# Four partial sums of squares on TensorE instead of two, and two modulation slices moved behind the sum, in the layer norms of a flow-matching trunk

## The chip, the cores and the metric

One core of a Trainium2 chip runs the whole program in one launch. The metric is the device time of that launch in microseconds, the median of several runs.

## What is computed

The reference is one inference step of a trunk of two layers for two groups of tokens, a context of 128 and a denoising step of 256, 384 tokens in all. A layer is an FFN, a mixer (a convolution module in layer 0, a bidirectional DeltaNet in layer 1) and a second FFN. After each of the six comes a layer norm, and the convolution module has one of its own: seven layer norms. The modulation `m` is a product of the condition with a large weight, `w_mod`.

```python
def layer_norm(x, g, b):
    xc = xf - jnp.mean(xf, -1, keepdims=True)
    var = jnp.mean(xc * xc, -1, keepdims=True)
    y = xc * lax.rsqrt(var + LN_EPS) * g.astype(jnp.float32) + b.astype(jnp.float32)
...
def adaln_params(cond, w_mod_l, b_mod_l):
    m = jax.nn.silu(cond) @ w_mod_l + b_mod_l
...
def run_trunk(...):
    for l in range(DEPTH):
        y = swiglu_ffn(modulate(x, m, 0), ffn_w_in[l, 0], ffn_w_out[l, 0])
        x = layer_norm(DEEPNORM_ALPHA * x + 0.5 * m[:, :, 2] * y, ln_g[l, 0], ln_b[l, 0])
        h = modulate(x, m, 1)
        ...                                  # conv_module or deltanet_mixer, then layer_norm
        y = swiglu_ffn(modulate(x, m, 2), ffn_w_in[l, 1], ffn_w_out[l, 1])
        x = layer_norm(DEEPNORM_ALPHA * x + 0.5 * m[:, :, 8] * y, ln_g[l, 2], ln_b[l, 2])
```

## The kernel before

Activations lie transposed: 1024 features are KC = 8 chunks of 128 partitions, the 384 tokens are the free dimension. Every weight product is done in three passes of split operands (`h_hi`, `h_lo`, `w_hi`, `w_lo`, lines 1468 to 1470). Weights come in units of 128 x 1024 through SyncE's queue into a ring of four (`w_raw`); ScalarE writes `w_hi` (L713) and VectorE `w_lo` (L963). The six stages are called s = 0 to 5 here: 0, 2, 3, 5 are FFNs, 1 is the convolution module and 4 the DeltaNet.

The order of work on each engine is written out by hand, and semaphores tie the engines together. Around a layer norm it is this.

- VectorE (`deviation`, L1013) subtracts the mean from the 8 chunks of `r` (L1017). ScalarE squares each chunk (L723), the first four into `square`, the last four into `h_full`, and counts them on `squared`.
- The eight squares are added pairwise: GpSimd (`sum_squares`, L589) adds the squares 0+1, 2+3 and then the two results (L595, counted on `sum_g`), VectorE does the same with 4 to 7 (L1023, `sum_v`). TensorE then multiplies the two remaining sums by `mean_w`, a 128 x 128 matrix of 1/1024 (L1507), which sums over the partitions and leaves the variance in a PSUM bank. I call each of these products a sum matmul; in float32 each is two instructions in the trace.
- ScalarE takes the root (L725, after loading its table), VectorE the reciprocal (L1027). Before that reciprocal VectorE also runs `meanwhile`: four tiny operations on the modulation and one weight unit (L963). Then VectorE scales the chunks (L1446) and modulates them into `h_full` (L1009), ScalarE makes `h_hi` (L717), GpSimd `h_lo` (L587), and chunk by chunk TensorE's first two units of the next stage start (`units_of_input`).
- TensorE fills the norm with other work (`variance`, L1497). In six of the seven norms (all but that of stage 5) it multiplies a group of `w_mod`, in eight slices k = 0 to 7 of four products (`mod_slice`, L1531): slices 0 to 3 (`BEFORE_NORM = 4`) beside the squares, 4 to 7 behind the sum matmuls. It then waits for the reciprocal and issues ten products of no use (`keep_warm`, L1495, 20 instructions in the trace), and only then the next stage's first products. In the norms of s = 0, 1, 2 and in that of the convolution module a second group of `w_mod` is multiplied one slice per chunk inside `units_of_input`; in those of s = 3 and 4 there is none.

A slice is 512 KB and has four buffers (`mod_raw[:, k % 4]`). SyncE may load slice k only when slice k - 4 has been multiplied, which `load_mod` waits for; the loads of the first group's slices 4 to 7, then of the second group, then of weight units stand in SyncE's one queue in that order (`load_norm_slices`, L441):

```python
                sp.wait_ge(mod_used, KC * i + (KC * g0 + k - 3))
                src = w_mod[g0 // 9, k * P:(k + 1) * P, ds(i * D + g0 % 9 * D, D)]
                sp.dma_start(mod_raw[:, k % 4], src).then_inc(mod_in[k % 4], 16)
```

Of the kernel before, what the change touches and what calls it, by code (L numbers as in the profile page):

```python
# [8 lines left out]
ALU = mybir.AluOpType  # L9
# [4 lines left out]
KC = D // P  # L14
# [4 lines left out]
T = TP + TS  # L19
# [37 lines left out]
def program(nc, x_prompt, x_sample, state_delta, c, c_ctx, w_mod, b_mod, ln_g, ln_b, ffn_w_in, ffn_w_out,  # L57
# [5 lines left out]
    with ctx:  # L63
# [23 lines left out]
        mean_w = sb("mean_w", [P, P])  # L87
# [118 lines left out]
        mean_ps, var_ps = bank[4], bank[5]  # L206
# [39 lines left out]
        sum_g = sem("sum_g")  # L246
# [120 lines left out]


        squares_at = [square[:, n] for n in range(4)] + [h_full[:, n] for n in range(4)]
        ADDS = ((0, 1), (2, 3), (0, 2))  # L370

        DN_CONSTS = 18 + 6 * UPPER
        SUM_ORDER = [*range(H, 2 * H), *range(H)]
# [28 lines left out]
        mod_glu = range(mod_in_chunk[1], mod_conv_chunk)  # L402
        mod_conv = range(mod_conv_chunk, mod_conv_chunk + MOD_IN_CONV_NORM)
        BEFORE_NORM = 4
        TABLES = (3, 4, 0, 1, 2)

        def early_raw(n):
# [159 lines left out]
        def _(pool):  # L567
# [19 lines left out]
                    pool.tensor_tensor(h_lo[:, o], h_full[:, o % 4], h_hi[:, o].bitcast(F32), ALU.subtract).then_inc(h_lo_ready, 1)  # L587

            def sum_squares(norm):  # L589
                for j, (a, b) in enumerate(ADDS):  # L590
                    if j < 2:
                        pool.wait_ge(squared, KC * norm + 2 * j + 2)
                    else:
                        pool.wait_ge(sum_g, 3 * norm + 2)
                    pool.tensor_tensor(squares_at[a], squares_at[a], squares_at[b], ALU.add).then_inc(sum_g, 1)  # L595

            def conv_on_pool():

# [361 lines left out]
        def _(dve):  # L960
# [52 lines left out]
            def deviation(norm, src, mean_there, count, meanwhile=None):  # L1013

                dve.wait_ge(mean_there, count)
                for o in range(KC):
                    dve.tensor_tensor(src[:, o], src[:, o], mean_ps[:, 0:T], ALU.subtract).then_inc(centred, 1)  # L1017
                for j, (a, b) in enumerate(ADDS):
                    if j < 2:
                        dve.wait_ge(squared, KC * norm + 2 * j + 6)  # L1020
                    else:
                        dve.wait_ge(sum_v, 3 * norm + 2)
                    dve.tensor_tensor(squares_at[4 + a], squares_at[4 + a], squares_at[4 + b], ALU.add).then_inc(sum_v, 1)  # L1023
                if meanwhile is not None:
                    meanwhile()
                dve.wait_ge(dev_ready, norm + 1)
                dve.reciprocal(rstd[:, :], rstd[:, :]).then_inc(rstd_ready, 1)  # L1027
                dve.wait_ge(rstd_ready, norm + 1)
# [436 lines left out]
        def _(pe):  # L1465
# [25 lines left out]
            def keep_warm(n):  # L1491


                for _ in range(n):
                    pe.matmul(bank[7][:, 0:P], mean_w[:, :], ident[:, :], start=True, stop=True)  # L1495

            def variance(norm, beside=()):  # L1497

                for o in range(KC):
                    pe.wait_ge(squared, KC * norm + o + 1)  # L1500
                    if o < BEFORE_NORM and beside:
                        mod_slice(beside[0], 0, o)
                    else:
                        keep_warm(1)
                for j, done in enumerate((sum_g, sum_v)):
                    pe.wait_ge(done, 3 * norm + 3)
                    mm = pe.matmul(var_ps[:, 0:T], mean_w[:, :], squares_at[4 * j], start=(j == 0), stop=(j == 1))  # L1507
                mm.then_inc(var_added, 1)
                for g in beside[:1]:
                    for k in range(BEFORE_NORM, KC):  # L1510
                        mod_slice(g, 0, k)
                if not beside:
                    keep_warm(2)
                pe.wait_ge(dev_ready, norm + 1)
                if not beside:
                    keep_warm(10)
                pe.wait_ge(rstd_ready, norm + 1)
                keep_warm(10)
# [424 lines left out]
```

## Time and profile before

| | before |
|---|---|
| median of 3 runs | 1929.6 us (1928.3 to 1929.68) |
| profiled execution, its own time | 1936.26 us |
| its span, first to last instruction | 1934.3 us |
| mean granted TensorE clock | 0.972 of full speed |
| TensorE matmul busy | 1816.0 us (94%) |
| VectorE busy | 1032.5 us (53%) |
| ScalarE busy | 774.4 us (40%) |
| GpSimd busy | 303.1 us (16%) |
| DMA | 254.12 MB, mean 131 GB/s |

The profile gives for each engine the union of its instructions' times. L-numbers are lines of the kernel. In its timeline consecutive instructions of one kind are merged into a row with a count, and brackets show how long the engine sat idle before the row and what ended that. Matmul records have modelled ends and overlap at their ends.

### The profile page before, as it was taken

The page shows a single profiled execution, that of the slowest core. Times are in us where ns is not written, and L with a number is a line of the kernel's source. Part 1 is how long each engine was busy: PE and PEld are TensorE (multiplying, and loading weights), DVE is VectorE, ACT ScalarE, POOL GpSimd, SP SyncE. Part 2 cuts the span into 40 slices and gives each one's busy share as a digit, 9 for nine tenths or more (in the row PEclk, how much of TensorE's full clock was granted, in tenths as well). Part 3 has the DMA queues.
Part 4 walks back from the last instruction along what each step waited for, and adds up shares of the span by engine and source line. Part 5 has one row for each costly group of instructions (what it writes and reads, how often), then busy time and mean ns, then how long its engine had stood idle before and what let it go on. Part 6 is the DMA issues. An engine that isn't in the chain of part 4 may idle for free.

```text
span 1934.3 us, 30387 instructions
## 1 busy us (share of the span) xinstructions
PE 1816.0 (94%) x11079; PEld 1667.9 (86%) x11079; DVE 1032.5 (53%) x1740; ACT 774.4 (40%) x1198; POOL 303.1 (16%) x357
## 2 busy tenths in 40 slices
PE   5999999897799999999999998899899998999998
PEld 3899999686578999988999997888788866999997
DVE  4433444899683344455444448766545547443444
ACT  2333333556343344234444335454434434444422
POOL 2000001666330000012000004000222223000001
PEclk8999999998899999999999999999899989999999
DMA  9764444754556443456443445422000034344440
GB/s 321 233 214 118 125 131 146 248 190 120 173 183 212 130 123 116 140 168 193 130 129 117 139 136 145 130 55 66 9 11 11 11 98 123 111 128 130 132 126 36
DMA packets 369961, 254.12 MB, mean 131 GB/s; under 512 B 9716, under 2 KB 350308, under 8 KB 369892
## 3 DMA queue, kind: packets, MB, share of 16 engines
q1 hardware_dynamic: 369104, 252.89, 42.9%
q8 instruction: 42, 0.69, 0.1%
q10 hardware_dynamic: 787, 0.32, 0.1%
q14 instruction: 28, 0.22, 0.0%
HBM read 250.55 MB, written 2.62 MB: 131 GB/s over the span
## 4 chain that ended last, share of the span: by engine, by line
PE 78%; DVE 13%; issue 3%; ACT 2%; DMA 1%; SPq 1%; POOL 1%; DVEq 0%; ACTq 0%
PE bank L1468 22%; PE bank L1470 22%; PE bank L1469 22%; DVE conv L1059 2%; PE bank L1531 2%; DVE tap_odd L1059 2%; DVE w_lo L963 1%; SPq L458 1%; DMA mod_raw<-in_w_mod 1%; PE bank L1739 1%; DVE h_full L1009 1%; DVE rstd L1027 1%; PE bank L1495 1%; PE bank L1673 1%; PE bank L1696 1%
## 5 line engine op out<-in xcount | busy, mean ns | idle before, releaser
L1468 PE MATMUL bank<-h_hi,w_hi 128*128 128x384 f32 x1920 | 656.0, 342 | 11.1 <-POOL h_lo L587 10.5
L1470 PE MATMUL bank<-h_hi,w_lo 128*128 128x384 f32 x1920 | 645.5, 336 | 0.0
L1469 PE MATMUL bank<-h_lo,w_hi 128*128 128x384 f32 x1920 | 645.2, 336 | 0.0
L963 DVE TENSOR_TENSOR w_lo<-w_raw,w_hi 128x1024 fp32r<-128x1024 f32 x336 | 431.0, 1305 | 190.5 <-ACT w_hi L713 188.7
L713 ACT ACTIVATE w_hi<-w_raw 128x1024 fp32r<-128x1024 f32 x336 | 344.3, 1050 | 314.3 <-PE bank L1470 294.9
L1468 PEld LDWEIGHTS bank<-h_hi,w_hi 128*128 128x128 f32 x1920 | 363.0, 189 | 46.3 <-issue 27.2
L1469 PEld LDWEIGHTS bank<-h_lo,w_hi 128*128 128x128 f32 x1920 | 362.9, 189 | 0.1
L1470 PEld LDWEIGHTS bank<-h_hi,w_lo 128*128 128x128 f32 x1920 | 362.7, 189 | 0.0
L1470 PE MATMUL bank<-act_hi,w_lo 128*128 128x384 f32 x704 | 235.9, 335 | 0.0
L1469 PE MATMUL bank<-act_lo,w_hi 128*128 128x384 f32 x704 | 235.8, 335 | 0.0
L1468 PE MATMUL bank<-act_hi,w_hi 128*128 128x384 f32 x704 | 235.8, 335 | 0.0
L1370 DVE TENSOR_TENSOR act_full<-silu_g,bank 128x384 f32<-128x384 f32 x88 | 48.8, 554 | 334.2 <-ACT silu_g L879 334.2
L700 POOL TENSOR_TENSOR r_sum<-r_sum,r 128x384 f32<-128x384 f32 x42 | 46.4, 1105 | 1063.9 <-DVE r L1408 1063.9
L879 ACT ACTIVATE silu_g<-bank 128x384 f32<-128x384 f32 x88 | 43.3, 492 | 383.3 <-PE bank L1470 383.3
L1470 PEld LDWEIGHTS bank<-act_hi,w_lo 128*128 128x128 f32 x704 | 132.2, 188 | 0.0
L1468 PEld LDWEIGHTS bank<-act_hi,w_hi 128*128 128x128 f32 x704 | 132.2, 188 | 0.0
L1469 PEld LDWEIGHTS bank<-act_lo,w_hi 128*128 128x128 f32 x704 | 132.2, 188 | 0.0
L1531 PE MATMUL bank<-mod_raw,cond 128*32 128x256 f32 x1024 | 78.5, 406 | 28.8 <-DMA mod_raw<-in_w_mod 17.2
L606 POOL TENSOR_TENSOR conv<-conv,row_prod 128x256 f32<-128x256 f32 x90 | 83.9, 933 | 36.9 <-ACT row_prod L905 24.8
L1372 DVE TENSOR_TENSOR act_lo<-act_full,act_hi 128x384 f32 (+1 forms) x88 | 49.2, 559 | 71.1 <-ACT act_hi L881 71.1
L1531 PEld LDWEIGHTS bank<-mod_raw,cond 128*32 128x32 f32 x1024 | 23.4, 111 | 70.3 <-DMA mod_raw<-in_w_mod 27.0
L663 POOL TENSOR_TENSOR h_full<-o_all,blocks 128x384 f32<-128x384 f32 x32 | 31.0, 996 | 293.7 <-ACT o_all L771 169.0
(303 smaller groups left out, 1823.4 us busy)
## 6 DMA issues: line engine op xcount, KB each, us to landing
w_raw<-in_ffn_w_in SPq DMA_DIRECT2D x176, 512.0 KB, 4.8
mod_raw<-in_w_mod SPq DMA_DIRECT2D x132, 512.0 KB, 5.3
w_raw<-in_ffn_w_out SPq DMA_DIRECT2D x64, 448.0 KB, 3.5
w_raw<-in_ffn_w_out SPq DMA_DIRECT2D x32, 512.0 KB, 3.7
w_raw<-in_dn_w_in SPq DMA_DIRECT2D x32, 512.0 KB, 3.9
w_raw<-in_cv_w SPq DMA_DIRECT2D x24, 512.0 KB, 4.0
mod_early<-in_w_mod SPq DMA_DIRECT2D x12, 512.0 KB, 9.7
w_raw<-in_dn_w_out SPq DMA_DIRECT2D x8, 512.0 KB, 3.9
```

Of the source, the lines that this page charges most:

```text
L606: pool.tensor_tensor(out, out, row_prod[:, n % 4], ALU.add).then_inc(tap_g, 1)
L700: pool.tensor_tensor(r_sum[:, :], r_sum[:, :], r[:, o], ALU.add).then_inc(r_summed, 1)
L713: act.activation(w_hi[:, slot], w_raw[:, slot], ACT.Copy).then_inc(w_hi_ready, 1)
L879: act.activation(silu_g[:, q], bank[2 + q][:, 0:T], ACT.Silu).then_inc(silu_ready, 1)
L963: dve.tensor_tensor(w_lo[:, slot], w_raw[:, slot], w_hi[:, slot].bitcast(F32), ALU.subtract).then_inc(w_lo_ready, 1)
L1059: dve.scalar_tensor_tensor(out, src, w, out, ALU.mult, ALU.add).then_inc(tap_v, 1)
L1370: dve.tensor_tensor(act_full[:, q], silu_g[:, q], bank[q][:, 0:T], ALU.mult).then_inc(act_ready, 1)
L1372: dve.tensor_tensor(act_lo[:, ds(2 * pair + q, 1)], act_full[:, ds(q, 1)], act_hi[:, ds(2 * pair + q, 1)].bitcast(F32), ALU.subtract).then ...
L1468: pe.matmul(ps, w_hi[:, w_slot, k], a_hi, start=start, stop=False)
L1469: pe.matmul(ps, w_hi[:, w_slot, k], a_lo, start=False, stop=False)
L1470: return pe.matmul(ps, w_lo[:, w_slot, k], a_hi, start=False, stop=stop)
L1531: mm = pe.matmul(mod_ps[half][MOD_COLS * j:MOD_COLS * (j + 1), :], cond[:, k, :], mod_raw[:, k % 4, MW * j:MW * (j + 1)], start=(k == 0), ...
```

## The change

GpSimd and VectorE do only their first two additions each. TensorE multiplies four partial sums instead of two. Beside the squares TensorE does slices 0 and 1 alone (`BESIDE_SQUARES = 2`); slices 2 and 3 come behind the sum matmuls, ahead of 4 to 7. The single `keep_warm(1)` at each of the squares 4 to 7 go. In the last norm, which has no slices, two `keep_warm(2)` stand in place of eight `keep_warm(1)`. The loads on SyncE's queue keep their order and their waits.

```diff
-        ADDS = ((0, 1), (2, 3), (0, 2))
...
+        BESIDE_SQUARES = 2
...
             def sum_squares(norm):
-                for j, (a, b) in enumerate(ADDS):
-                    if j < 2:
-                        pool.wait_ge(squared, KC * norm + 2 * j + 2)
-                    else:
-                        pool.wait_ge(sum_g, 3 * norm + 2)
-                    pool.tensor_tensor(squares_at[a], squares_at[a], squares_at[b], ALU.add).then_inc(sum_g, 1)
+                for a in (0, 2):
+                    pool.wait_ge(squared, KC * norm + a + 2)
+                    pool.tensor_tensor(squares_at[a], squares_at[a], squares_at[a + 1], ALU.add).then_inc(sum_g, 1)
...
-                for j, (a, b) in enumerate(ADDS):
-                    if j < 2:
-                        dve.wait_ge(squared, KC * norm + 2 * j + 6)
-                    else:
-                        dve.wait_ge(sum_v, 3 * norm + 2)
-                    dve.tensor_tensor(squares_at[4 + a], squares_at[4 + a], squares_at[4 + b], ALU.add).then_inc(sum_v, 1)
+                for a in (4, 6):
+                    dve.wait_ge(squared, KC * norm + a + 2)
+                    dve.tensor_tensor(squares_at[a], squares_at[a], squares_at[a + 1], ALU.add).then_inc(sum_v, 1)
...
             def variance(norm, beside=()):
 
-                for o in range(KC):
+                for o in range(BESIDE_SQUARES):
                     pe.wait_ge(squared, KC * norm + o + 1)
-                    if o < BEFORE_NORM and beside:
+                    if beside:
                         mod_slice(beside[0], 0, o)
                     else:
-                        keep_warm(1)
-                for j, done in enumerate((sum_g, sum_v)):
-                    pe.wait_ge(done, 3 * norm + 3)
-                    mm = pe.matmul(var_ps[:, 0:T], mean_w[:, :], squares_at[4 * j], start=(j == 0), stop=(j == 1))
+                        keep_warm(2)
+                for j in range(4):
+                    pe.wait_ge((sum_g, sum_v)[j // 2], 2 * norm + j % 2 + 1)
+                    mm = pe.matmul(var_ps[:, 0:T], mean_w[:, :], squares_at[2 * j], start=(j == 0), stop=(j == 3))
                 mm.then_inc(var_added, 1)
                 for g in beside[:1]:
-                    for k in range(BEFORE_NORM, KC):
+                    for k in range(BESIDE_SQUARES, KC):
                         mod_slice(g, 0, k)
```

On TensorE, in the norm of stage 0, the order before from the third slice on is this (`mod_in0` to `mod_in3` are the slices' four buffers, `squared` the squares):

```order
L1531 MATMUL bank<-mod_raw,cond 32x256 [waits mod_in2,squared]
L1531 MATMUL bank<-mod_raw,cond 32x256 x3
L1531 MATMUL bank<-mod_raw,cond 32x256 [waits mod_in3,squared]
L1531 MATMUL bank<-mod_raw,cond 32x256 x3
L1495 MATMUL bank<-ident,mean_w 128x128 [waits squared] x4
L1507 MATMUL bank<-square,mean_w 128x384 [waits sum_g]
L1507 MATMUL bank<-h_full,mean_w 128x384 [waits sum_v]
L1531 MATMUL bank<-mod_raw,cond 32x256 [waits mod_in0]
L1531 MATMUL bank<-mod_raw,cond 32x256 x3
```

and in the changed kernel, at the same place, from the second slice on:

```order
L1525 MATMUL bank<-mod_raw,cond 32x256 [waits mod_in1,squared]
L1525 MATMUL bank<-mod_raw,cond 32x256 x3
L1501 MATMUL bank<-square,mean_w 128x384 [waits sum_g] x2
L1501 MATMUL bank<-h_full,mean_w 128x384 [waits sum_v] x2
L1525 MATMUL bank<-mod_raw,cond 32x256 [waits mod_in2]
L1525 MATMUL bank<-mod_raw,cond 32x256 x3
L1525 MATMUL bank<-mod_raw,cond 32x256 [waits mod_in3]
L1525 MATMUL bank<-mod_raw,cond 32x256 x3
L1525 MATMUL bank<-mod_raw,cond 32x256 [waits mod_in0]
```

The slices of the buffers 2 and 3 (slices 2 and 3) have moved behind the sum matmuls, of which there are four, and the four single products on `ident` are gone.

On VectorE, in the same norm, before:

```order
L1017 TENSOR_TENSOR r<-r,bank 128x384 x7
L1023 TENSOR_TENSOR h_full<-h_full 128x384 [waits squared] x2
L1023 TENSOR_TENSOR h_full<-h_full 128x384 [waits sum_v]
L992 TENSOR_SCALAR scale<-mod 128x16 [waits mod_ready]
L1000 TENSOR_TENSOR h_scale<-scale,params 128x16 [waits small]
L1001 TENSOR_TENSOR h_shift<-scale,params 128x16
L1003 TENSOR_TENSOR h_shift<-h_shift,mod 128x16 [waits folded]
L963 TENSOR_TENSOR w_lo<-w_raw,w_hi 128x1024 [waits w_hi_ready]
L1027 RECIPROCAL rstd<-rstd 128x384 [waits dev_ready]
```

and in the changed kernel:

```order
L1014 TENSOR_TENSOR r<-r,bank 128x384 x7
L1017 TENSOR_TENSOR h_full<-h_full 128x384 [waits squared] x2
L989 TENSOR_SCALAR scale<-mod 128x16 [waits mod_ready]
L997 TENSOR_TENSOR h_scale<-scale,params 128x16 [waits small]
L998 TENSOR_TENSOR h_shift<-scale,params 128x16
L1000 TENSOR_TENSOR h_shift<-h_shift,mod 128x16 [waits folded]
L960 TENSOR_TENSOR w_lo<-w_raw,w_hi 128x1024 [waits w_hi_ready]
L1021 RECIPROCAL rstd<-rstd 128x384 [waits dev_ready]
```

The third addition is gone, and what stood behind it follows the second.

## Rows read from the trace of the kernel before

**Rows 1.** The page: busy time of each engine, share of the span, instructions.

```profile
PE 1816.0 (94%) x11079; PEld 1667.9 (86%) x11079; DVE 1032.5 (53%) x1740; ACT 774.4 (40%) x1198; POOL 303.1 (16%) x357
```

**Rows 2.** Timeline, norm of s = 0: start us, us, engine, line, operation, [idle before <-releaser].

```profile
334.93 2.03 PE L1531 MATMUL bank<-mod_raw,cond 128*32 128x256 f32 x32 [1.20 <-ACT square L723]
...
335.42 3.48 POOL L595 TENSOR_TENSOR square<-square 128x384 f32<-128x384 f32 x3 [13.01 <-ACT square L723]
...
337.49 2.42 DVE L1023 TENSOR_TENSOR h_full<-h_full 128x384 f32<-128x384 f32 x3
...
339.96 0.91 PE L1507 MATMUL bank<-h_full,mean_w 128*128 128x384 f32 x2
...
340.41 1.22 DVE L963 TENSOR_TENSOR w_lo<-w_raw,w_hi 128x1024 fp32r<-128x1024 f32 x1
...
...
341.54 2.55 DVE L1027 RECIPROCAL rstd<-rstd 128x384 f32<-128x384 f32 x1
```

**Rows 3.** Lines L1023 and L595, stretches 337.4:338.0 and 338.2:338.9: ns min/median/max, starts.

```profile
L1023 DVE TENSOR_TENSOR h_full<-h_full x1: 552/552/552, 337.5 to 337.5; 128x384 f32<-128x384 f32 x1
...
L1023 DVE TENSOR_TENSOR h_full<-h_full x1: 1150/1150/1150, 338.2 to 338.2; 128x384 f32<-128x384 f32 x1
L595 POOL TENSOR_TENSOR square<-square x1: 1405/1405/1405, 337.5 to 337.5; 128x384 f32<-128x384 f32 x1
```

**Rows 4.** Timeline, same norm, from the sum to the next stage.

```profile
340.80 1.07 PE L1531 MATMUL bank<-mod_raw,cond 128*32 128x256 f32 x16
343.32 0.64 PE L1531 MATMUL bank<-mod_raw,cond 128*32 128x256 f32 x8 [0.59 <-DMA mod_raw<-in_w_mod]
344.24 2.47 PE L1495 MATMUL bank<-ident,mean_w 128*128 128x128 f32 x20 [0.27 <-DVE rstd L1027]
...
346.02 1.16 POOL L587 TENSOR_TENSOR h_lo<-h_full,h_hi 128x384 fp32r<-128x384 f32 x1 [7.13 <-ACT h_hi L717]
347.32 0.41 PE L1468 MATMUL bank<-h_hi,w_hi 128*128 128x384 f32 x1 [0.62 <-POOL h_lo L587]
```

**Rows 5.** SyncE's slice loads of that norm; landing times of the first four (L427, 335.5:337.3).

```profile
335.63 8.76 SPq L427 DMA_DIRECT2D mod_raw<-in_w_mod  x8
...
DMA to landing us min/median/max: 3.9/5.1/6.3
```

**Rows 6.** Timeline, the convolution module's norm, TensorE.

```profile
499.10 3.64 PE L1531 MATMUL bank<-mod_raw,cond 128*32 128x256 f32 x32 [1.20 <-ACT square L723]
...
503.85 0.81 PE L1507 MATMUL bank<-square,mean_w 128*128 128x384 f32 x2
504.50 0.81 PE L1507 MATMUL bank<-h_full,mean_w 128*128 128x384 f32 x2
...
509.12 0.64 PE L1531 MATMUL bank<-mod_raw,cond 128*32 128x256 f32 x8 [0.61 <-DMA mod_raw<-in_w_mod]
509.69 4.13 PE L1495 MATMUL bank<-ident,mean_w 128*128 128x128 f32 x20
513.58 0.42 PE L1468 MATMUL bank<-h_hi,w_hi 128*128 128x384 f32 x1
```

**Rows 7.** Windows of L1495: us, PE and PEld busy, granted clock, DMA share, GB/s.

```profile
567.87:572.00 4.13, 4.13 (x20) 3.94 (x20) 0.59 0.92 341
344.24:346.71 2.47, 2.47 (x20) 2.27 (x20) 1.00 1.04 403
```

**Rows 8.** Timeline, norm of s = 1: an `h_lo`, and second-group slices of two chunks.

```profile
572.63 1.01 POOL L587 TENSOR_TENSOR h_lo<-h_full,h_hi 128x384 fp32r<-128x384 f32 x1 [0.79 <-ACT h_hi L717]
...
572.99 0.64 PE L1531 MATMUL bank<-mod_raw,cond 128*32 128x256 f32 x8
...
574.83 0.64 PE L1531 MATMUL bank<-mod_raw,cond 128*32 128x256 f32 x8
```

**Rows 9.** TensorE's waits in 1171:1184, norm of s = 3: us in total, times, longest.

```profile
PE bank L1468 <- POOL h_lo L587: 3.6, 7, 0.7
```

**Rows 10.** Timeline, last norm, TensorE.

```profile
1918.09 1.49 PE L1507 MATMUL bank<-square,mean_w 128*128 128x384 f32 x2
```

## The prediction

> **What bounds the kernel now.** I read the page first: TensorE's matmuls are busy 94% of the span [rows 1], so time is lost where TensorE waits. The seven layer norms are such places. I went through the timeline of each, from the squares to the next stage's first product, and asked at every step which wait ends last.
>
> The norm of stage 0 shows the pattern. Two paths run side by side.
>
> The *sum path*: the additions on GpSimd and VectorE, the last sum matmul (339.96 to 340.87), then the root, and the reciprocal from 341.54 on [rows 2], then scaling, modulation and `h_lo` of chunk 0, which is ready at 346.02 + 1.16 = 347.18; the first product starts at 347.32 [rows 4].
>
> The *slice path*: slice 4 may be loaded once slice 0 has been multiplied. SyncE issues slices 4 to 7 within some 1.4 us from 335.63 on, as slices 0 to 3 finish, and the landings lie 3.9 to 6.3 us behind their issues [rows 5]. TensorE gets the last one, slice 7, at 343.32, after a wait for the DMA, and can then go through the warm-up (344.24, 2.47 us, over at 346.71) [rows 4]. So the slice path has only 347.32 - 346.71 = 0.6 us to spare. That margin is what the change touches.
>
> **Part 1: the third additions.** The last sum matmul waits for VectorE's third addition, over at 337.49 + 2.42 = 339.91 [rows 2]. Of the three, the first takes 0.55 us, but the second, from 338.2 on, 1.15 us, while GpSimd's third runs, itself 1.41 us instead of some 1.02 [rows 3]. With both third additions gone the second has a GpSimd at rest beside it. I give it 0.55 us, as the unhindered one: it ends at some 338.7, and the last sum matmul starts at 338.77 instead of 339.96, 1.19 us earlier. If the second addition stayed at 1.15 us, the gain would be only 0.60; those are the two ends. The Trainium skill ("SBUF — State Buffer", "SBUF: two separate sides") says that a VectorE operation with two SBUF inputs and a GpSimd operation lock each other out of a shared port pair for a whole instruction. By that rule the gain is 1.19 us; without it, 0.60; 1150 ns beside 552 ns agree with it.
>
> **Part 2: two more sum matmuls.** Sum matmuls that are back to back start 504.50 - 503.85 = 0.65 us apart [rows 6]. The first three need sums that are ready by about 336.4, 337.5 and 338.1, so in stage 0 all but the last are off the path: the third, issued at 338.1, holds TensorE to 338.75. Cost there: nothing; the cover is the wait for VectorE's last addition. Where the clock is at half that cover is gone: a sum then takes twice 0.65. The 32 slice instructions of the convolution norm took 3.64 us against 2.03 in stage 0 [rows 2, 6], so TensorE starts that norm at the lower level. There slices 0 and 1 would be through by about 499.10 + 2 x 0.9 = 500.9, and four sums from then on, the first two at half speed, let the last start at about 503.9 instead of 504.50: 0.6 us earlier. In stage 1's norm, which starts the same way, also some 0.6.
>
> **Part 3: what follows the root.** VectorE's weight unit, L963, lies between the additions and the reciprocal and ends as that begins (340.41 + 1.22 = 341.63 against 341.54; records overlap a little) [rows 2]. It stands behind the additions, so it moves forward by the same 1.19 us and doesn't hold the gain back. The sum path's first `h_lo` thus comes 1.19 us earlier, at 346.0.
>
> **Part 4: slices 2 and 3 behind the sum.** TensorE starts a slice 340.80 - 339.96 = 0.84 us after a last sum matmul starts [rows 2, 4], so slice 2 now starts at 338.77 + 0.84 = 339.61. A load was issued 335.63 - 334.93 = 0.70 us after its slice's start [rows 2, 5]: the load of slice 6 goes out at 340.3 and that of 7 some 0.46 us (1.4 us over three steps) later, instead of at 336.6 and 337.0. By then the queue has nothing under way but the end of slice 5. A load with nothing ahead of it landed after 3.9 us, the next ones (6.3 - 3.9 + 1.4) / 3 = 1.26 us behind each other [rows 5]: slice 6 at 344.2, slice 7 at 345.5. Slice 7 on TensorE at 345.5, 2.2 us later than before, warm-up 0.57 later (509.12 to 509.69 [rows 6]), and the first product 0.24 us before the warm-up's recorded end (509.69 + 4.13 against 513.58 [rows 6]): 346.1 + 2.23 = 348.3. Against 347.32 that is **+1.0 us** in the norms of stages 0 and 2, which show the same times relative to their start.
>
> The removed `keep_warm(1)`s were filling; they cost and give nothing. Behind slices 6 and 7 on SyncE's queue stand the second group's loads and two weight units. They go out later by up to 3 us at first, but each lands 1.26 us behind the last either way, and the units are needed some 20 us later: nothing.
>
> In the convolution norm the slice path already ends last: slice 7 after a DMA wait at 509.12, warm-up of 4.13 us, first product at 513.58 [rows 6]. Slice 2 would start at 503.9 + 0.74 = 504.6, load 6 go out at 505.3 and land at 509.2, slice 7 at 510.5: **+1.4 us**. In stage 1's norm, which I work out in the same way, slices 2 and 3 come a little sooner: **+1.2 us**.
>
> **Part 5: does a delay pass through?** With a second group TensorE takes 574.83 - 572.99 = 1.84 us a chunk [rows 8], while a new `h_lo` comes every 1.01 + 0.79 = 1.80 us [rows 8]. It can't catch up, so in these four norms (0, convolution, 1, 2) the first product's delay stays. Without it a chunk is only its six products, and TensorE waits for `h_lo` at seven chunks [rows 9]: in stages 3 and 4 a late start of a few us is made good and the sum path's **-1.2 us** counts.
>
> **Part 6: the clock.** The warm-up takes 2.47 us at a granted clock of 1.00, and 4.13 at a mean of 0.59, that is mostly at 1.2 GHz instead of 2.4 [rows 7]. The slow ones follow a stretch in which TensorE did little but wait for slices 6 and 7. In stages 0 and 2 TensorE will wait for slice 6 some 2.5 us and for slice 7 some 0.8, and the clock may fall there too: 0 to +1.66 us each, I take +0.85. In the convolution's and stage 1's norms it is down already; with the warm-up 1.2 us later in that low stretch a part may come back: 0 to -1.66, I take -0.4 each.
>
> **Part 7: the last norm.** No slices; its sums run at half speed (1.49 us for one [rows 10]), so four of them may eat what the additions give. 0 to -1.2 us, I take -0.4.
>
> **Sum.** 2 x (1.0 + 0.85) + (1.4 - 0.4) + (1.2 - 0.4) - 2 x 1.2 - 0.4 = **+2.7 us**. On the profiled execution (1936.26 us) that is 1939.0; it lay 6.7 us above the median of the runs, 1929.6, which I take as the base: **1932.3 us**. A measurement of this kernel can tell about 0.2% from no change, 3.9 us; +2.7 is within it.
>
> **Rivals.**
>
> *Slower: the clock falls in all four slice-bound norms.* Parts 4 and 6 at their upper end: 2 x (1.0 + 1.66) + 1.4 + 1.2 - 2.4 = +5.5, so 1935.1 us; with the second addition still slow +0.6 more in each place that waits for it, +7 or so. For it: the idle stretch becomes as bare as those ahead of the two slow warm-ups. Against: the clock stayed up over shorter DMA waits. It decides if the clock has fallen by the time the warm-up begins. The Trainium skill ("TensorE: Matmul & The Clock Gate", "Part 1: The HAM clock gate") says that an idle engine is throttled to half its clock and that activity releases it; by that rule this rival is what the longer waits bring. The trace agrees in two norms of six.
>
> *Faster: the slices don't decide.* If load 7 landed 2.5 us earlier than I work out, the sum path would count in every norm: -1.2 in five and some -0.6 in the convolution and stage 1; at most 7 x -1.2 = -8.4, so 1921.2 us. For it: the sum path ends last in stages 0 and 2 now. Against: the loads' wait for slices 2 and 3 stands in the code, and a load takes 3.9 us even with nothing ahead of it [rows 5].
>
> *The delay is made good in the stages.* Then stages 3 and 4 and the last norm remain, -2.8: 1926.8 us. Against: TensorE's 94%, and VectorE's taps in the convolution stage start from the first units.
>
> **Chances.** Forecast, from -1 to +3.9: 0.44. Clock rival, above +3.9: 0.30. Made good, down to -3.9: 0.12. Faster, beyond -3.9: 0.14. So faster 0.14, same 0.56, slower 0.30. The range: the lower end is that of the delays made good, -2.8, near which the lower bounds of the clock terms and the last norm come out too (2 x 1.0 + 1.4 + 1.2 - 3.3 - 2.4 - 1.2 = -2.3); the upper, +6.8, is close to that of the clock rival with the slow addition. 1926.8 to 1936.4.
>
> **What would show it.** Right: VectorE's additions are two of 0.55 us each in a norm; the reciprocal starts 1.2 us earlier relative to the mean's subtraction; TensorE waits some 3 us for the DMA at slices 6 and 7; first product 1.0 later in stage 0, `h_lo` waits in stages 3 and 4 ending 1.2 earlier. Wrong: slice 7 on TensorE before 343.5 in stage 0's terms, a second addition of over 1 us, or input chunks closer than 1.8 us behind a late start.

## The result and the profile after

| | before | after |
|---|---|---|
| median | 1930.88 us (6 runs, 1928.3 to 1933.09) | 1938.48 us (6 runs, 1936.93 to 1939.95) |
| ratio of after to before | | 1.0039, 95% interval 1.0025 to 1.0053 |
| profiled execution, span | 1934.3 us | 1937.9 us |

The changed kernel is slower by 7.6 us or 0.39%. The forecast was 1932.3 us, no change that can be told, with a range up to 1936.4: the direction of its sum was right, its size was not.

The page of the changed kernel, span and busy times (the counterpart of [rows 1]):

```profile
span 1937.9 us, 30305 instructions
...
PE 1816.3 (94%) x11051; PEld 1670.6 (86%) x11051; DVE 1022.9 (53%) x1733; ACT 773.5 (40%) x1198; POOL 292.7 (15%) x350
```

VectorE is 9.6 us less busy and GpSimd 10.4 us, and the span is longer all the same. The timeline of stage 0's norm in the changed kernel, to be read against [rows 2] and [rows 4]; it begins 0.17 us earlier in the span:

```profile
335.24 1.97 POOL L592 TENSOR_TENSOR square<-square 128x384 f32<-128x384 f32 x2 [13.00 <-ACT square L720]
...
337.31 1.23 DVE L1017 TENSOR_TENSOR h_full<-h_full 128x384 f32<-128x384 f32 x2
...
338.01 1.49 PE L1501 MATMUL bank<-h_full,mean_w 128*128 128x384 f32 x4
...
339.44 1.94 PE L1525 MATMUL bank<-mod_raw,cond 128*32 128x256 f32 x32
...
340.18 2.55 DVE L1021 RECIPROCAL rstd<-rstd 128x384 f32<-128x384 f32 x1
...
343.91 0.64 PE L1525 MATMUL bank<-mod_raw,cond 128*32 128x256 f32 x8 [2.54 <-DMA mod_raw<-in_w_mod]
...
344.66 1.15 POOL L587 TENSOR_TENSOR h_lo<-h_full,h_hi 128x384 fp32r<-128x384 f32 x1 [7.45 <-ACT h_hi L714]
...
346.12 1.08 PE L1525 MATMUL bank<-mod_raw,cond 128*32 128x256 f32 x8 [1.56 <-DMA mod_raw<-in_w_mod]
```

The sum path did what it was to do: the additions are two of 0.55 us, the reciprocal starts 6.59 us after the mean's subtraction instead of 7.78, and the first `h_lo` is ready at 345.8. But slices 2 to 5 run as one block behind the sum (339.44), and then TensorE waits 2.54 us for slice 6 and 1.56 for slice 7. Slice 7 takes 1.08 us instead of 0.64: the granted clock is 0.50 there, and 0.68 over the warm-up that follows. The rows behind that:

```profile
347.13 3.57 PE L1489 MATMUL bank<-ident,mean_w 128*128 128x128 f32 x20
350.45 0.42 PE L1462 MATMUL bank<-h_hi,w_hi 128*128 128x384 f32 x1
```

The warm-up takes 3.57 us instead of 2.47, and the first product comes at 350.45, 4.6 us after its `h_lo`. The issues and landings of loads 6 and 7 (line L427 of SyncE, stretch 340 to 340.9; in the first row how long issuing took in ns and when the two issues were, in the second the minimum, median and maximum time to landing):

```profile
L427 SPq DMA_DIRECT2D mod_raw<-in_w_mod x2: 328/815/1302, 340.1 to 340.6; - x2
...
DMA to landing us min/median/max: 3.7/4.6/5.5
```

Load 6 landed after 3.7 us, load 7 after 5.5, 2.2 us behind it. The first two such loads of each norm are spaced 1.2 to 1.3 us.

I measured every norm in the same way, from the start of the mean's subtraction (L1017 before, L1014 after) to the end of the last `w_hi` x `h_hi` product of the eight input chunks; for the last norm to the start of the reciprocal. Both are read from the timelines. "Before" has two columns, since the kernel before was profiled a second time (below).

| norm of stage | before, first profile | before, second | after |
|---|---|---|---|
| 0 | 27.54 | 27.52 | 30.67 |
| convolution | 29.47 | 28.03 | 32.35 |
| 1 | 29.21 | 27.75 | 29.90 |
| 2 | 27.55 | 27.54 | 31.23 |
| 3 | 26.51 | 26.51 | 25.60 |
| 4 | 26.53 | 26.52 | 25.56 |
| last | 7.92 | 7.79 | 7.90 |
| sum | 174.7 | 171.7 | 183.2 |
| DeltaNet stage, between the norms of 3 and 4 | 433.5 | 428.0 | 428.7 |

The norms account for the difference: +8.5 us against the first profile, +11.5 against the second; the median of the runs, +7.6, is near the first. The first profile's DeltaNet stage was 5.5 us longer than in the second and 4.8 us longer than in the changed kernel, with nothing changed there. So the difference of the two first spans (3.6 us) understates the norms' loss.

### The profile page after: what moved, and what is told of

Its sections match the earlier page's. It is cut to its first block, busy times and chain, and to the rows that moved or that the text cites. A ratio compares the mean times of both kernels' runs of the same rounds, so it can differ in the third digit from the quotient of the medians.

```text
span 1937.9 us, 30305 instructions
## 1 busy us (share of the span) xinstructions
PE 1816.3 (94%) x11051; PEld 1670.6 (86%) x11051; DVE 1022.9 (53%) x1733; ACT 773.5 (40%) x1198; POOL 292.7 (15%) x350
## 4 chain that ended last, share of the span: by engine, by line
PE 80%; DVE 11%; issue 3%; DMA 2%; ACT 2%; SPq 1%; POOL 1%; DVEq 0%; ACTq 0%
PE bank L1462 23%; PE bank L1463 22%; PE bank L1464 22%; PE bank L1525 3%; DVE conv L1053 2%; DMA mod_raw<-in_w_mod 2%; DVE tap_odd L1053 2%; PE bank L1489 1%; DVE w_lo L960 1%; SPq L458 1%; PE bank L1501 1%; PE bank L1733 1%; POOL square L592 1%; PE bank L1710 1%; PE bank L1701 1%
```

## The experiments

Theory: loads 6 and 7 wait for slices 2 and 3, which now come behind the sum, and TensorE's clock falls while it waits. Main rival: the two additional sums on TensorE are what costs. Ratios are to the kernel before on the same chip, with 95% intervals; its runs there spread from 1926.8 to 1938.7 us. Edits are against the changed kernel, other than where the text says so. Where I say when something happens in a norm, it is counted from the start of the mean's subtraction.

### Four sums without the move

```diff
-        BESIDE_SQUARES = 2
+        BESIDE_SQUARES = 4
```

> The changed kernel with the slices as before the change: 0 to 3 beside the squares, four partial sums behind them. Slice theory (what costs is that the loads of slices 6 and 7 wait for slices 2 and 3): SyncE's loads go out as in the kernel before, slice 7 reaches TensorE some 9.5 us after the mean's subtraction starts in the norms of stages 0 and 2 as before, the reciprocal starts 1.2 us earlier. Gain 0.6 us each in stages 0 and 2 (then the warm-up ends last), 0 in the convolution's and stage 1's norms, 1.0 to 1.2 each in stages 3 and 4: about -3.5 us against the kernel before, 1927. Rival (four sums on TensorE are what costs, for instance at the low clock): the norms stay longer than before, +3 us or more, 1934 or above.

Measured: median 1925.09 us, ratio 0.9957 (0.9943 to 0.9972): faster than the kernel before. The reciprocal starts 6.63 us after the mean's subtraction and slice 7 reaches TensorE after 9.47 us in stage 0's norm, both as expected. As the cause of the loss the rival falls: with four sums and without the move the kernel gains. Two more things differ. The constant also sets the filler in the last norm, four `keep_warm(2)` here and two in the changed kernel; the reciprocal of that norm started at 6.57 us here and at 7.90 there, but with two it also started at 6.57 in the version with the waits filled (below), so the filler is not what decides. And the single `keep_warm(1)`s at the squares are gone in every version but the next; what they alone do was not measured.

The expected place of the gain was partly wrong. Norms and last norm sum to 168.8 us, 2.9 less than in the second profile of before: -1.2 in each of stages 3, 4 and the last, and +0.2, +0.4, 0 and +0.1 in stage 0's, the convolution's, stage 1's and stage 2's. In the norms of stages 0 and 1 the clock fell at slice 7 and the first product came 0.3 us later than before, though TensorE had waited for the loads about as long (0.63 us for slice 7) as in stage 2's norm, where the clock stayed up. In the convolution's norm four sums did cost: the clock is at half there from the squares on, and the reciprocal started at 8.62 us instead of 8.20. In stage 2's norm the first product did come 1.1 us earlier, but the gain was gone four chunks later. TensorE in that norm, at slice 4 of the second group:

```profile
881.20 0.64 PE L1525 MATMUL bank<-mod_raw,cond 128*32 128x256 f32 x8 [1.19 <-DMA mod_raw<-in_w_mod]
```

That load stands behind two weight units in SyncE's queue, which landed 7.1 and 9.9 us after their issue:

```profile
L421 SPq DMA_DIRECT2D w_raw<-in_ffn_w_in x2: 379/606/832, 869.5 to 870.0; - x2
...
DMA to landing us min/median/max: 7.1/8.5/9.9
```

The profiled execution is 2.6 us below that of before in the same series (1925.5 against 1928.07), the ratio gives more: the runs of before spread over 10 us, and the one profiled there is among the lowest (it is shown below, under the kernel profiled again).

### The move without the four sums

This edit is against the kernel before.

```diff
-                    if o < BEFORE_NORM and beside:
+                    if o < 2 and beside:
...
-                    for k in range(BEFORE_NORM, KC):
+                    for k in range(2, KC):
                         mod_slice(g, 0, k)
```

> The kernel before with nothing changed but slices 2 and 3 moved behind its two sum matmuls. Slice theory: loads 6 and 7 go out another 1.2 us later than in the changed kernel, since the sum itself comes 1.2 us later: about +4.5 us in each of the norms of stages 0 and 2, +3 in the convolution's, +2 in stage 1's, 0 in stages 3 and 4, where TensorE catches up: +14 us against the kernel before. Rival (the four sums cost): close to the kernel before, at most +3 us.

Measured: median 1944.99 us, ratio 1.0056 (1.0033 to 1.0078), +10.8 us; the norms sum to 187.8 us, 16.1 above the second profile of before and 13.1 above the first. The expected +14 us was too much in all and differently spread: +3.5 us in stage 0's norm, +4.6 in the convolution's, +4.7 and +3.2 in those of stages 1 and 2, against the second profile. Its norm of stage 2 (slices 2 to 5, then slices 6 and 7, then the warm-up):

```profile
878.00 1.93 PE L1531 MATMUL bank<-mod_raw,cond 128*32 128x256 f32 x32
882.82 1.08 PE L1531 MATMUL bank<-mod_raw,cond 128*32 128x256 f32 x8 [2.88 <-DMA mod_raw<-in_w_mod]
884.10 1.08 PE L1531 MATMUL bank<-mod_raw,cond 128*32 128x256 f32 x8 [0.20 <-DMA mod_raw<-in_w_mod]
885.11 3.02 PE L1495 MATMUL bank<-ident,mean_w 128*128 128x128 f32 x20
```

By the medians (1944.99 against 1938.48 us) and by the norms (187.8 against 183.2 us) the move by itself costs more than the whole change, as the theory has it; the intervals of the two ratios, 1.0056 and 1.0039, overlap. Together with the first experiment: in the changed kernel the missing third additions gain, the move costs more than that.

### Three slices beside the squares

```diff
-        BESIDE_SQUARES = 2
+        BESIDE_SQUARES = 3
```

> The changed kernel with three slices beside the squares, so that only slice 3 and with it load 7 come behind the sum. Slice theory: load 7 goes out where load 6 did in the changed kernel and lands 1.2 us or more sooner, slice 7 reaches TensorE some 10.4 us after the mean's subtraction starts in stages 0 and 2 (9.5 before, 11.7 to 12.5 changed, 9.5 with all four beside), and the time lies between the sums-only version and the changed kernel, about 1928 to 1933 us. If what costs were a single cost of having any slice behind the sum, it would be as slow as the changed kernel, 1938.

Measured: median 1933.48 us, ratio 1.0012 (0.9998 to 1.0026), between the version with four slices beside the squares (0.9957) and the changed one (1.0039). Slice 7 reaches TensorE at 10.8 us in stages 0 and 2, where it was 9.5 and 9.6 with four slices beside the squares and 12.5 and 11.7 with two; the norms sum to 174.9 us, between 168.8 and 183.2. The interval lies clear of that with four slices and just touches that of the changed kernel. So it is not one cost of having any slice behind the sum: the time goes with when slice 7's load may start.

### The kernel before, profiled again

> The kernel before once more, unchanged, for a second profile. Its profiled execution of the first page took 5.4 us longer than the median of its runs, and the changed kernel's profile makes up 4.9 us against it in the DeltaNet stage, where nothing was changed. If that is variation of one execution, this profile has a DeltaNet stage 4 to 5 us shorter and a span of about 1929. If the changed kernel really gains there, the stage is as long as in the first profile.

Measured: 1928.07 us, span 1926.2 us, 8.1 us below the first profile, and the DeltaNet stage 5.5 us shorter. It was variation between executions, and in the DeltaNet stage it is TensorE's clock. The same two stretches of the DeltaNet stage and the convolution's norm in the first profile (us, busy times and counts by engine, granted clock, DMA share, GB/s):

```profile
1435.00:1500.00 65.00, 59.04 (x423) 53.30 (x422) 33.24 (x108) 26.33 (x70) 18.25 (x30) 0.95 0.04 12
1565.00:1590.00 25.00, 21.76 (x64) 15.65 (x63) 7.37 (x10) 4.75 (x9) 10.71 (x9) 0.66 0.12 48
505.00:515.00 10.00, 7.82 (x63) 5.75 (x66) 8.84 (x9) 7.56 (x13) 4.51 (x4) 0.83 0.81 294
```

and in the second:

```profile
1432.50:1497.50 65.00, 58.91 (x444) 53.29 (x443) 34.48 (x114) 27.31 (x72) 18.27 (x30) 1.00 0.04 12
1558.00:1583.00 25.00, 21.28 (x72) 14.22 (x70) 9.02 (x14) 7.06 (x12) 10.64 (x9) 0.80 0.19 75
504.50:514.50 10.00, 8.07 (x73) 4.86 (x71) 7.94 (x10) 6.45 (x11) 3.37 (x3) 1.00 0.91 330
```

The clock column (0.95, 0.66, 0.83 against 1.00, 0.80, 1.00) is where the executions differ. (The last window begins 1 us earlier in its norm than that of the first profile; moved by that 1 us it has 1.00 too.) For the first 257 us of the DeltaNet stage the instructions of VectorE, ScalarE and GpSimd start within 0.08 us of each other in the two executions. Then the first has TensorE's clock at half for some us from 1442 on and is 1.46 us behind afterwards, again from 1490 on, 2.8 us behind, and by the end 5.5 us.

In the convolution's norm the warm-up went from 4.13 us [rows 6] to 2.47:

```profile
509.31 2.47 PE L1495 MATMUL bank<-ident,mean_w 128*128 128x128 f32 x20
```

There the waits were not the same. TensorE's wait for slice 6, in the first profile and in the second:

```profile
507.88 0.64 PE L1531 MATMUL bank<-mod_raw,cond 128*32 128x256 f32 x8 [1.57 <-DMA mod_raw<-in_w_mod]
...
507.35 0.64 PE L1531 MATMUL bank<-mod_raw,cond 128*32 128x256 f32 x8 [0.39 <-DMA mod_raw<-in_w_mod]
```

In stage 1's norm, whose warm-up also took 2.47 us in the second profile, this wait was 1.12 and 0.32 us. In the convolution's norm load 6 was issued at 4.01 us in both executions and landed 5.9 us later in the first, 4.9 in the second; in stage 1's norm slices 0 to 3 had run at half clock in the first, and load 6 went out 1.1 us later. So in the DeltaNet stage the same program, with the same waits, has the clock at half at a place in one execution and not in another, and in the two norms the slow warm-up stands behind a longer wait.

### The waits filled

```diff
                     for k in range(BESIDE_SQUARES, KC):
+                        keep_warm({6: 8, 7: 3}.get(k, 0))
                         mod_slice(g, 0, k)
```

> The changed kernel with eight more products of no use ahead of slice 6 and three ahead of slice 7, so that TensorE is not idle while it waits for those loads. If the fallen clock is what made the delay larger than forecast, the warm-up behind slice 7 takes 2.5 us in every norm instead of up to 4.3, with the loads as late as before: about -1.4 us in stage 0's norm, -2.4 in stage 2's, -1.7 in the convolution's and in stage 1's, nothing in stages 3 and 4, so -6 to -7 us against the changed kernel. If late landings alone are the cause: within 1 us of the changed kernel.

Measured: median 1931.78 us, ratio 1.0001 (0.9985 to 1.0016), against 1.0039 of the changed kernel: about 7 us less. In stage 2's norm the waits are now covered and the warm-up takes 2.50 us again:

```profile
870.91 2.05 PE L1489 MATMUL bank<-ident,mean_w 128*128 128x128 f32 x16
873.43 0.64 PE L1526 MATMUL bank<-mod_raw,cond 128*32 128x256 f32 x8 [0.47 <-DMA mod_raw<-in_w_mod]
874.00 0.94 PE L1489 MATMUL bank<-ident,mean_w 128*128 128x128 f32 x6
876.46 0.64 PE L1526 MATMUL bank<-mod_raw,cond 128*32 128x256 f32 x8 [1.53 <-DMA mod_raw<-in_w_mod]
877.03 2.50 PE L1489 MATMUL bank<-ident,mean_w 128*128 128x128 f32 x20
```

In the changed kernel the same place reads (slice 7, the warm-up and the first product):

```profile
879.08 1.08 PE L1525 MATMUL bank<-mod_raw,cond 128*32 128x256 f32 x8 [0.61 <-DMA mod_raw<-in_w_mod]
880.09 4.64 PE L1489 MATMUL bank<-ident,mean_w 128*128 128x128 f32 x20
884.38 0.67 PE L1462 MATMUL bank<-h_hi,w_hi 128*128 128x384 f32 x1
```

The norms sum to 176.0 us, 7.2 below the changed kernel's 183.2 and 4.3 above the second profile of before. In the four norms with a second group the fillers took 5.4 us off, in the last, where they are not, 1.3 came from a clock that happened to stay up. The 4.3 us are a net figure. The four norms are still 7.9 us longer than in the second profile of before, and stages 3, 4 and the last give back 3.6. So of the 13.3 us that those four norms lost between the second profile and the changed kernel, 5.4 go with the clock, and 7.9 remain with late slices; in this execution load 7 landed 2.9 and 3.0 us behind load 6 in stages 0 and 2, later than in the changed kernel.

### The second group's loads held back

```diff
                 for g in groups[1:]:
+                    if part == 0:
+                        sp.wait_ge(mod_used, KC * g)
                     for k in range(4 * part, 4 * part + 4):
```

> The changed kernel with the second group's loads held back until slice 7 of the first group has been multiplied. In stage 0's norm load 7 landed 2.2 us behind load 6 in the changed kernel, and 3.0 in stage 2's with filled waits, though two loads that are alone land 1.25 us apart. If the second group's loads, issued while load 7 is under way, take bandwidth from it: load 7 lands 1.25 us behind load 6 in every norm, slice 7 reaches TensorE 11.6 to 11.7 us after the mean's subtraction starts in stages 0 and 2 (12.5 and 11.7 in the changed kernel), and the second group then arrives late. If the gap has another cause, it stays 2 us or more in some norm.

Measured: 1945.02 us, a single run. In stage 0's norm, loads 6 and 7, issued at 341.08 and 341.51, still landed 2.2 us apart (344.77 and 346.96), with no load behind them in the queue:

```profile
L427 SPq DMA_DIRECT2D mod_raw<-in_w_mod x2: 328/781/1234, 341.1 to 341.5; - x2
...
DMA to landing us min/median/max: 3.7/4.6/5.4
```

The stretch between the two landings, as a window (the last three numbers are the granted clock, the DMA engines' busy share and GB/s):

```profile
344.77:346.96 2.19, 1.08 (x8) 0.20 (x8) 2.19 (x5) 1.41 (x3) 1.16 (x1) 0.50 0.41 159
```

The DMA engines were busy 41% of it, so later loads don't take the bandwidth. In four other norms of the same execution the two landed 1.2 to 1.3 us apart, in stage 4's 2.0. Why load 7 is now and then 1 us and more late stays open. That the whole kernel became slower is no surprise: the second group came late to the input chunks (31.4 to 32.7 us in the norms of 0, 1 and 2).

### Which third addition it was

What had slowed VectorE's second addition, [rows 3]? Both kernels have four slices beside the squares and three sums on TensorE. In the first GpSimd keeps its third addition and VectorE adds twice:

```diff
+                for j, (a, b) in enumerate(((0, 1), (2, 3), (0, 2))):
...
+                for n, (done, count, j) in enumerate(((sum_g, 3 * norm + 3, 0), (sum_v, 2 * norm + 1, 4), (sum_v, 2 * norm + 2, 6))):
```

> The sums-only version with GpSimd's third addition kept: three sums on TensorE (GpSimd's one and VectorE's two). If VectorE's second addition was slow because GpSimd's third ran beside it, it takes some 1.1 us again here, although nothing else is added on VectorE, and the reciprocal starts some 7.2 us after the mean's subtraction begins, against 7.78 before and 6.63 with four sums. If the 1.15 us had another cause: 0.56 us, and 6.6.

In the second VectorE keeps its third and GpSimd adds twice:

```diff
+                for j, (a, b) in enumerate(((4, 5), (6, 7), (4, 6))):
...
+                for n, (done, count, j) in enumerate(((sum_g, 2 * norm + 1, 0), (sum_g, 2 * norm + 2, 2), (sum_v, 3 * norm + 3, 4))):
```

> The sums-only version with VectorE's third addition kept and GpSimd's not: three sums on TensorE. If GpSimd's addition is what slowed VectorE's second: all three of VectorE's take 0.56 us, and the reciprocal starts some 7.2 us after the mean's subtraction begins. If not: the second takes 1.15 us, and 7.8 as before.

Measured, a single run each: 1931.93 and 1929.22 us, which tells nothing of the time, with the kernel before at a median of 1931.14 us; the additions are what they were for. VectorE's with GpSimd's third kept (ns, minimum, median and maximum):

```profile
L1020 DVE TENSOR_TENSOR h_full<-h_full x14: 544/851/1399, 338.1 to 1914.2; 128x384 f32<-128x384 f32 x14
```

and with GpSimd's third gone:

```profile
L1020 DVE TENSOR_TENSOR h_full<-h_full x21: 555/557/559, 337.4 to 1912.0; 128x384 f32<-128x384 f32 x21
```

All 21 take 0.56 us once GpSimd doesn't add beside them. With GpSimd's third kept, one of the two in each norm takes 1.15 or 1.40 us and the other 0.54 to 0.56. The reciprocal starts at 7.17 to 7.19 us in six of the seven norms without that addition, as expected (8.34 in the convolution's). With it, 7.2 us was expected too; it started at 7.60 to 8.03 us in four norms and at 9.04 to 9.44 us in those of stages 0, 1 and 2: TensorE idled 2 us for GpSimd's sum and in stage 0's norm did most of the two last sums with the clock at half, which I hadn't expected.

### A version that beats both

Two steps on top of the four sums without the move. First, the two weight units behind the second group's slices 4 to 7 in SyncE's queue, here for the FFN stages:

```diff
-                        ffn_in_units(s, 1, which=range(0, 2))
                         load_norm_slices(mod_norm_chunk[s - 1], 1)
+                        ffn_in_units(s, 1, which=range(0, 2))
```

> The sums-only version (four sums, slices 0 to 3 beside the squares) with one more change on SyncE's queue: the two weight units of the next stage's second pair are loaded behind slices 4 to 7 of the second group, not ahead of them. In the sums-only version stage 2's first product came 1.1 us earlier, but its chunks gave that back, since TensorE waited 1.19 us for slice 4 of the second group, whose load stood behind those two units. If that queue is what takes the gain, the wait goes and the input phases of stages 0 to 2 end 1.0 us earlier each: 2 to 3 us below the sums-only version, -5 to -6 us against the second profile of the kernel before. If TensorE's 1.84 us a chunk is the limit anyway, no difference within 1 us.

Measured: median 1926.55 us, ratio 0.9971 (0.9956 to 0.9985). The norms of stages 0 and 2 fell from 27.69 and 27.61 us to 26.42 and 26.38; that of stage 1, where the clock fell in both, stayed (27.71). Only stage 2's shows the queue at work: its first product came at the same time in both (12.43 and 12.42 us). In stage 0's the first product came 1.4 us sooner, since the clock had fallen in the sums-only profile and stayed up here. The norms sum to 166.5 us against 168.8, but no gain in time is shown: the intervals of 0.9971 and 0.9957 overlap, and in this profile the DeltaNet stage was one of the long ones (432.6 us). Second, on top of that, some of the warm-up into the DMA waits:

```diff
                     for k in range(BESIDE_SQUARES, KC):
+                        keep_warm({6: 2, 7: 2}.get(k, 0))
                         mod_slice(g, 0, k)
...
-                keep_warm(10)
+                keep_warm(6 if beside else 10)
```

> The same with two products of no use ahead of slice 6 and two ahead of slice 7, and six instead of ten behind the reciprocal in the norms with slices. If the warm-up behind slice 7 is on the path where slices end last and where the clock has fallen, the first product of stages 1 and 4 and of the convolution's second half comes up to 1.5 us earlier: 1 to 3 us below the version without it. If h_lo ends last everywhere already: no difference within 1 us; slower if six products leave the clock low at the start of the input phase.

Measured: median 1923.4 us (1922.09 to 1924.58), ratio 0.9948 (0.9931 to 0.9965): 0.5% faster than the kernel before. That it beats the two versions with 0.9957 and 0.9971 is not shown, the intervals overlap. Stage 1's norm fell to 26.37 us, like those of 0 and 2, and its products follow without the clock falling:

```profile
565.74 0.71 PE L1489 MATMUL bank<-ident,mean_w 128*128 128x128 f32 x4
566.45 0.64 PE L1526 MATMUL bank<-mod_raw,cond 128*32 128x256 f32 x8
567.02 1.60 PE L1489 MATMUL bank<-ident,mean_w 128*128 128x128 f32 x12
569.40 0.41 PE L1462 MATMUL bank<-h_hi,w_hi 128*128 128x384 f32 x1 [0.78 <-POOL h_lo L587]
```

The last row is the sign that the slices no longer decide: TensorE waits for `h_lo`.

The convolution's norm is where this version loses, 29.16 us against 28.03 in the second profile of before. Its reciprocal starts at 9.34 us, and its four sums read:

```profile
503.59 2.66 PE L1501 MATMUL bank<-square,mean_w 128*128 128x384 f32 x4
506.08 1.45 PE L1501 MATMUL bank<-h_full,mean_w 128*128 128x384 f32 x4
```

With the clock at half for the first of them they take 3.9 us, where two took 1.5 [rows 6].

## Why the prediction was wrong

**Part 1, right.** The reciprocal starts 1.18 to 1.19 us earlier in five norms. All of VectorE's additions are at 0.55 to 0.56 us, and the two three-sum kernels show that it was GpSimd's third addition that held one of them up. The exclusive use of a shared port pair that the Trainium skill gives in "SBUF — State Buffer", "SBUF: two separate sides", agrees with all 21 additions that had no GpSimd addition beside them (0.56 us) and with the 14 that had one in each norm (half of them 1.15 or 1.40 us).

**Part 2, right where the clock is up.** With four sums and without the move the kernel is faster. At half clock they don't come free: in the convolution's norm the reciprocal started 0.34 us earlier in the changed kernel, not 0.6, and with all four slices beside the squares it started at 8.62 to 9.34 us instead of 8.02 and 8.20. In stage 1's norm, where I had worked out the same 0.6, it started 1.18 us earlier, since the clock was up at its start.

**Part 3, right.** The first `h_lo` of stage 0's norm was ready at 345.8 us; worked out 346.0, on a clock 0.17 ahead.

**Part 4, right in mechanism and, taken together, in size.** Slice 7 was to start 2.2 us later in stages 0 and 2; it came 3.0 and 2.3 us later. Load 6 landed on time (343.87 in stage 0's norm; worked out 344.2, on a clock 0.17 ahead), load 7 at 346.07 instead of 345.5. The 1.26 us between two landings, taken as fixed, held in three of the four norms and was 2.2 us in stage 0's, 0.95 us more. Slice 7's start plus the prediction's own 0.57 and 2.23 us says when the first product would have come at full clock. In the changed kernel that is 1.8, 1.6, 0.7 and 0.9 us later than in the first profile of before (stage 0's, the convolution's, stage 1's and stage 2's norm; for the convolution's and stage 1's the same sum was taken there, in stages 0 and 2 the first product itself, at 13.56 and 13.57 us). Together it is 5.0 us, where the forecast had 4.6.

**Part 6, the clock, is the term that failed: its direction in stages 0 and 2 was right, its size was not.** It stood at a net +0.9 us (twice +0.85, twice -0.4). The first products came later than that full-clock time by 1.5, 2.5, 1.7 and 2.5 us in the changed kernel, and by 0, 1.7, 1.7 and 0 in the first profile: the clock cost 4.9 us more than before, 4.0 more than forecast. With the waits filled those four norms are 5.4 us shorter. The warm-up took 3.57 us in stage 0's norm and 4.64 in stage 2's, where the low clock also reached back to slice 7 (1.08 us instead of 0.64) and forward into the first products (0.67 us instead of 0.42). I had let the fallen clock cost at most 1.66 us a norm, the warm-up's share. And for the convolution's and stage 1's norms I took the first profile's slow warm-ups as the state of the kernel before and booked a part of them as a gain, where the clock took 0.9 us more in the one and the same in the other; the second profile shows that they come and go. The convolution's norm lost 2.9 us against the first profile and 4.3 against the second, where I had +1.0.

**Part 5, half right.** The delays passed through, and stages 3 and 4 gained 0.9 to 1.0 us against the 1.2 forecast. But I named only TensorE's pace as what keeps a gain from counting in stages 0 to 2. The sums-only kernel shows in stage 2's norm that the second group's load behind two weight units did it.

**Part 7.** The last norm gained nothing, an end of its range: its clock fell in the changed kernel as in the first profile. It gains 1.2 us where the clock stays up.

**The sum.** Forecast +2.7 us; norm by norm against the first profile +3.1, +2.9, +0.7, +3.7, -0.9, -1.0 and 0.0, together +8.5, where the forecast had +1.85, +1.0, +0.8, +1.85, -1.2, -1.2 and -0.4. The measured +7.6 is nearest to the rival in which the clock falls in all four slice-bound norms (+5.5 to +7); I gave it 0.30 as an upper end, and should have made it the forecast once the waits I worked out for slices 6 and 7 (2.5 and 0.8 us) came out longer than those ahead of the two slow warm-ups (1.57 and 0.61 us, 1.12 and 0.61 us). The rule of the Trainium skill named beside that rival ("TensorE: Matmul & The Clock Gate", "Part 1: The HAM clock gate"), an idle engine throttled to half its clock, agrees with the changed kernel: the granted clock over the warm-ups behind those waits was 0.68, 0.50, 0.59 and 0.50 in the four norms. The base was also low: the kernel before had a median of 1929.6 us in the first three runs, 1930.9 in six.

## What to carry to other kernels

When filler work is moved, ask first which load waits for it: in stage 0's norm slices 2 and 3, 0.64 us of work each, started 3.8 us later, and the next loads of their buffers went out 3.8 and 3.7 us later. Where an engine waits for a DMA ahead of a warm-up, put the warm-up into the wait, not behind it. And profile the kernel before twice: what differs between two executions of the same program (here 8 us, 5.5 of them in one stage by the clock alone) must not be booked as a property of the kernel.

## What the runs showed of the hardware that was not expected

- The same program has TensorE's clock at half in different places from one execution to the next: the DeltaNet stage took 427.6 to 428.8 us in nine profiles and 432.6 to 433.5 in three, and the kernel before spread from 1926.8 to 1938.7 us.
- Two slice loads issued 0.43 us apart mostly land 1.2 to 1.3 us apart, but at times 1.9 to 3.0, once with nothing queued behind them and the DMA engines 41% busy in between. The cause is open.
- A weight unit of 512 KB, 128 x 8 rows of 512 bytes, landed up to 3.3 us behind the one before it (876.62 and 879.88 us in the sums-only kernel), a slice of the same size in rows of 4 KB typically 1.26 us.
